# Spreading the conditioning steps of a two-block model differently over two neighbouring stages

## What was changed

In each of the "mla" units 1, 2 and 3 the steps tied to pieces 5 and 6 go from three to two each (eight steps in a unit become six). The six steps so taken away are tied to pieces 1, 3, 3, 4, 4 and 5 of unit 0 of "out1". The total stays 128 steps in eight groups. The seventh group now ends in "mla" unit 3 at a later place in the list, so that its sum over partitions falls in unit 0 of "out1" instead of "mla" unit 3; the wait of TensorE ahead of "out1" is lowered by one to match.

```diff
 _units += [("cq", i, range(8)) for i in (1, 2)] + [("diff", i, (0, 1, 2, 3, 4, 9, 10, 11, 12, 13)) for i in range(4)]
-_units += [("mla", i, (4, 5, 5, 5, 6, 6, 6, 7)) for i in (1, 2, 3)] + [("out1", 1, range(8))]
+_units += [("mla", i, (4, 5, 5, 6, 6, 7)) for i in (1, 2, 3)]
+_units += [("out1", 0, (1, 3, 3, 4, 4, 5)), ("out1", 1, range(8))]
...
                 n = COUNT["mla"] - 1
-                te.wait_ge(s_acol, 7)
+                te.wait_ge(s_acol, 6)
                 mla(0, n)
                 mla(1, n)
```

## The program it belongs to

```python
# first block, odd layer
q = (rmsnorm(c_q, q_norm) @ w_uq)           # latent attention ("mla"), 8 heads
kv = (rmsnorm(c_kv, kv_norm) @ w_ukv)
y_c = causal_mla_attention(q, k_c, v_c).reshape(B, S, MLA_WIDTH) * jax.nn.silu(mla_gate)
...
x = x + jnp.concatenate([y_c, y_d], axis=-1) @ w_out      # "out1"

# second block
sc, scc = jax.nn.silu(c), jax.nn.silu(c_ctx)
shift_x, scale_x, gate_x = jnp.split((sc @ ada_w[i] + ada_b[i])[:, None, :], 3, axis=-1)
shift_c, scale_c, gate_c = jnp.split(scc @ ada_w[i] + ada_b[i], 3, axis=-1)
```

## The kernel as it stood

| what | value |
|---|---|
| time, median of 3 runs | 2791.35 us |
| profiled execution, its own time | 2791.76 us |
| its span | 2790.1 us |
| TensorE busy | 2682.4 us (96%) |
| VectorE busy | 1749.9 us (63%) |
| ScalarE busy | 1278.6 us (46%) |
| mean DMA rate | 192 GB/s |
| granted TensorE clock, mean | 0.986 of full speed |

### Its profile

How to read it: one execution, slowest core, us unless ns; L and a number is a source line. 1 busy time by engine, 2 the same in 40 slices (tenths; PEclk the granted TensorE clock), 3 DMA queues, 4 the chain that set the end, 5 groups by cost and what they waited for, 6 DMA issues and landing times.

```text
span 2790.1 us, 47619 instructions
## 1 busy us (share of the span) xinstructions
PE 2682.4 (96%) x18449; PEld 2500.2 (90%) x18449; DVE 1749.9 (63%) x2260; ACT 1278.6 (46%) x1702; POOL 18.4 (1%) x33
## 2 busy tenths in 40 slices
PE   7999999998899799999999999999999999999997
PEld 7999889998888699999989988889999999999886
DVE  6868878786875755545557545566775555555644
ACT  5557444555545444434443344444454444444443
POOL 1000000000000000000000000000000000000000
PEclk9999999999999899999999999999999999999999
DMA  6565866764566455655568645547875555556553
GB/s 190 147 200 167 277 185 197 221 204 142 187 213 213 155 179 173 194 163 184 175 194 265 205 144 181 191 152 235 282 256 183 180 187 174 188 173 195 175 201 138
DMA packets 450706, 534.59 MB, mean 192 GB/s; under 512 B 32955, under 2 KB 343750, under 8 KB 449670
## 3 DMA queue, kind: packets, MB, share of 16 engines
q1 hardware_dynamic: 447840, 522.29, 58.5%
q0 software_dynamic: 2064, 10.11, 1.2%
q10 hardware_dynamic: 662, 0.25, 0.0%
HBM read 530.46 MB, written 2.10 MB: 191 GB/s over the span
## 4 chain that ended last, share of the span: by engine, by line
PE 80%; DVE 8%; ACT 4%; DMA 4%; DVEq 3%; issue 1%; SPq 1%; ACTq 0%
PE banks L1802 15%; PE banks L1804 14%; PE banks L1803 14%; PE banks L1813 10%; PE banks L1814 10%; PE banks L1815 10%; DVE w_lo L1197 3%; DMA w_raw<-in_ev_w_in 2%; ACT w_hi L673 1%; PE banks L2195 1%; DVEq L1188 1%; PE banks L1965 1%; ACT scr_a L794 1%; DMA w_raw<-in_od_w_in 1%; SPq L492 1%
## 5 line engine op out<-in xcount | busy, mean ns | idle before, releaser
L1197 DVE TENSOR_TENSOR w_lo<-w_raw,w_hi 128x1024 fp32r<-128x1024 f32 (+2 forms) x848 | 974.4, 1160 | 744.2 <-ACT w_hi L673 723.1
L673 ACT ACTIVATE w_hi<-w_raw 128x1024 fp32r<-128x1024 f32 (+2 forms) x848 | 842.8, 1005 | 1012.4 <-PE banks L1815 394.6
L1802 PE MATMUL banks<-act_hl,w_hi 128*128 128x256 f32 x4048 | 1169.3, 289 | 37.5 <-DVE w_lo L1197 14.2
L1803 PE MATMUL banks<-act_hl,w_hi 128*128 128x256 f32 x4048 | 1149.9, 284 | 0.0
L1804 PE MATMUL banks<-act_hl,w_lo 128*128 128x256 f32 x4048 | 1149.7, 284 | 0.0
L1802 PEld LDWEIGHTS banks<-act_hl,w_hi 128*128 128x128 f32 x4048 | 780.4, 193 | 53.9 <-issue 21.7
L1803 PEld LDWEIGHTS banks<-act_hl,w_hi 128*128 128x128 f32 x4048 | 781.0, 193 | 1.9 <-issue 0.7
L1804 PEld LDWEIGHTS banks<-act_hl,w_lo 128*128 128x128 f32 x4048 | 780.5, 193 | 0.0
L1813 PE MATMUL banks<-w_hi,act_hl 128*128 128x512 f32 (+3 forms) x1376 | 510.5, 371 | 7.9 <-DVE w_lo L1197 5.7
L1814 PE MATMUL banks<-w_lo,act_hl 128*128 128x512 f32 (+3 forms) x1376 | 509.8, 370 | 0.0
L1815 PE MATMUL banks<-w_hi,act_hl 128*128 128x512 f32 (+3 forms) x1376 | 508.7, 370 | 0.0
(11 more groups left out here) (275 smaller groups left out, 1643.7 us busy)
## 6 DMA issues: line engine op xcount, KB each, us to landing
w_raw<-in_od_w_in SPq DMA_DIRECT2D x256, 512.0 KB, 3.9
w_raw<-in_ev_w_in SPq DMA_DIRECT2D x256, 256.0 KB, 3.8
w_raw<-in_l_w_in SPq DMA_DIRECT2D x96, 512.0 KB, 4.3
w_raw<-in_l_w_in SPq DMA_DIRECT2D x128, 256.0 KB, 3.2
ada_ring<-in_ada_w SPq DMA_DIRECT2D x128, 256.0 KB, 4.3
w_raw<-in_l_w_out SPq DMA_DIRECT2D x64, 512.0 KB, 5.0
y_mix<-in_ada_w SPq DMA_DIRECT2D x128, 256.0 KB, 3.3
const_b<-in_ada_w SPq DMA_DIRECT2D x128, 256.0 KB, 4.8
```

Of the source, the lines that this page charges most:

```text
L673: last = nc.scalar.activation(dst(w_hi[:, p % RING, :]), src(w_raw[:, p % RING, :]), ACT.Copy)
L1197: last = tt(dst(w_lo[:, p % RING, :]), src(w_raw[:, p % RING, :]), dst(w_hi[:, p % RING, :]).bitcast(F32), ALU.subtract)
L1802: mm(out, hi, a[:, kt, 0:T], start=start, stop=False, skip_group_check=True)
L1803: mm(out, hi, a[:, kt, T:2 * T], start=False, stop=False, skip_group_check=True)
```

## Forecast, written ahead of the run

TensorE bounds the whole span, but VectorE the second half of each later latent-attention unit. Waits of 4.3 us plus 0.7 us of clock gave 5.0 us, with unit 3 given back: 2786.4 us, range 2783.6 to 2789.2.

## Timing with the edit

Run time stayed within half a per cent, down by 0.34%.

The changed kernel takes 2782.55 us, the median of 7 runs (2779.51 to 2784.74), against 2791.23 us for the kernel before in 7 runs (2789.81 to 2792.13): 8.7 us faster, a ratio of 0.9966 with a 95% interval of 0.9957 to 0.9976. The profiled execution took 2781.63 us.

A forecast was written before the change was run, and what follows sets the result against it.

The forecast's parts named there:

- 4.3 us of waits: Latent-attention units 1 and 2: TensorE's waits at pieces 6 and 7, 1.36 + 1.06 + 1.86 us, gained and kept.
- 0.7 us of clock: Unit 2's slow stretch, 1.45 us lost, may go, but a longer projection wait may bring one; counted as 0.7 us.
- two steps fewer bring piece 7 forward by 3 us: Later latent-attention units: two 1.5 us steps fewer on VectorE bring piece 6 forward 1.5 us, piece 7 3 us.
- forecast to cancel: Unit 3's 2.03 us gain is given back in the projection's first unit; last heads' output comes about when before.
- 8.7 us of VectorE's idle time and head start: Projection's first unit: 5.7 us idle plus 3 us earlier arrival, against 9 us of six steps, leaving 0.3 us.
- a longer wait ahead of piece 6: Projection's first unit: TensorE waits longer there, giving back the 2.03 us of unit 3.
- the DMA traffic is moved, not enlarged, and the projection's start has room for it: Loads of the moved steps, at the projection's start: no added traffic and room for it, so no term in the sum.

## Review

### Why the prediction was right in the units and wrong in the sum

The prediction said 2786.4 us, in a range of 2783.6 to 2789.2 us; the kernel takes 2782.55 us. The direction was right, and the gain, 8.7 us, is well over the 5.0 us that it summed.

**The main cause.** In each later latent-attention unit VectorE worked without a pause from the softmax to the last piece, and TensorE waited for it and for the load queue behind it. Two conditioning steps fewer per unit, and the loads of their two tiles, take these waits, summed over the three units, from 6.3 to 0.9 us. Units 1 and 2 became 2.83 and 3.04 us shorter, 5.87 us together. The second part, which the prediction didn't have: a wait of 2.14 us in the projection's second unit, and some microseconds at half clock behind it, went away. The number that shows whose they were: with GpSimd's 3 MB of loads cut to a sixteenth on both sides the change shortens the stretch from the softmax of unit 1 to the next norm by 4.79 us; with them in place by 8.40 us, so 3.6 us hang on these loads. With the loads in place the 8.40 us are 5.87 us in units 1 and 2 and 2.53 us behind them; with the loads cut, 5.84 us and a loss of 1.05 us. These are figures of one trace of each kernel.

**Units 1 and 2: 4.3 us of waits and 0.7 us of clock forecast, 5.87 us measured.** Right in kind, a little small. Of the waits 3.9 us went (4.28 us before, 0.35 after), and with them the whole slow stretch in unit 2, a clock of 0.71 over 5 us: 1.45 us. The sum had counted half of it, since a longer wait in the projection might bring such a stretch there; one did come there, but beside VectorE's own delay (below). But the step "two steps fewer bring piece 7 forward by 3 us" was told of VectorE alone, and that was half the mechanism. With one of three steps at two pieces of each unit made short (8 columns in place of 512) in the kernel before and all loads left in place, units 1 and 2 gained only 1.02 and 0.69 us, because piece 7's weights stood in the load queue behind conditioning tiles whose ring was full. Issuing these weights early gained nothing by itself (2790.12 against 2790.39 us); together with the short steps it gained 3.27 us in the two units. Why the two edits stop short of 5.87 us is read from a trace (short steps that still take 0.46 us, tiles that still stand in the queue) and not isolated. The change moves steps and tiles at once, and so loosens both holds.

**Unit 3 and the projection's unit 0: forecast to cancel, and they do.** The prediction set the six steps, 9 us, against 8.7 us of VectorE's idle time and head start, and so let the last heads' output come when it came before. It does: VectorE takes it up 46.45 us after the softmax of unit 3 before the change (821.07 - 774.62 us) and 46.46 us after it (816.31 - 769.85 us). Up to the rotary sum 1.63 us are won, and 1.63 us are lost behind it. The form of the loss was another one than forecast. It was to be a longer wait ahead of piece 6. In fact the step at piece 1 sits ahead of the rotary sum; with the six steps made short the kernel had 1.07 us less up to that sum. TensorE's wait for it grew from 2.05 to 3.41 us, and 3.4 us of the records behind it are at half clock, where it ran 6 matmuls in 2 us in place of 10. This stretch makes TensorE's last product for the heads end at 816.22 us, and VectorE, with its five other steps, is free for it at 816.31 us, both about 1.6 us later behind the rotary sum than before. Making these five steps short gained nothing (20.77 against 20.75 us from the rotary sum to the last mixing step), since TensorE was as late; what they cost without the slow stretch no run shows. That the two amounts cancel to 0.01 us is in part luck: the 9 and 8.7 us are VectorE's time alone, and TensorE's slow stretch happened to be as long as VectorE's delay.

**The step that failed: the sum gave no term to anything behind the projection's first unit, on the ground that "the DMA traffic is moved, not enlarged, and the projection's start has room for it".** What happened there was worth 2.53 us from the last mixing step to the next norm, and 3.6 us by the pair with the loads cut; without it the time would have been about 2785 us, inside the range. The ground is not false, since TensorE had no wait for a load in the projection's first unit. But the traffic was weighed as an amount, and the place where it was already too dense, in unit 1 of the projection, was left out. There the kernel before moved 364 GB/s from 826 to 838 us and 384 GB/s from 840 to 846 us, and lost 2.14 us of waiting and then clock: the trace before the change showed both, at 840 us. The second miss is one of size, the 0.7 us for the clock in unit 2 that came out as 1.45 us. The Trainium skill, in "DMA: Bandwidth & Descriptors", section "Issuing engines are not separate DMA queues", says that transfers of different issuing engines run on the same 16 DMA engines and interleave. The trace agrees: from 824 to 840 us GpSimd's queue took 54.8% of the engines' time and the weights' queue 34.2%, and a weight load took 12.7 us to land, 6.4 us with GpSimd's loads cut.

**Why the wait went with the change** is read from two traces and was not isolated by a run. The 3 MB start when VectorE ends the last mixing step, and piece 3 of the next unit is loaded behind that. Before, TensorE started piece 6 at 824.17 us, 0.05 us after the mixing step ended. After, a group's sum over partitions had moved into this unit, 1.7 us on TensorE just ahead of piece 5:

```profile
816.05 0.95 PE L1966 MATMUL banks<-ones,acc_x 128*128 128x1 f32 x8
816.86 1.03 PE L1966 MATMUL banks<-ones,acc_c 128*128 128x1 f32 x8
```

Piece 6 starts at 820.62 us, 1.27 us after the mixing step ended (818.12 + 1.23 = 819.35 us). So TensorE comes 1.2 us later to piece 3, measured from the burst's start. And the load landed sooner. The load queue's issue of it and ScalarE's copy behind it, before the change and after:

```profile
825.28 0.37 SPq L492 DMA_DIRECT2D w_raw<-in_l_w_out  x1
...
837.86 1.06 ACT L673 ACTIVATE w_hi<-w_raw 128x1024 fp32r<-128x1024 f32 x1 [9.49 <-DMA w_raw<-in_l_w_out]
```

```profile
820.51 0.37 SPq L493 DMA_DIRECT2D w_raw<-in_l_w_out  x1
...
831.90 1.06 ACT L674 ACTIVATE w_hi<-w_raw 128x1024 fp32r<-128x1024 f32 x1 [7.23 <-DMA w_raw<-in_l_w_out]
```

12.6 us from issue to copy before, 11.4 us after. 1.2 + 1.2 us cover the 2.14 us. The traces with other edits fit: the kernel before with short steps in the units, with piece 7's load early, and with both, all with GpSimd's loads whole, took 12.6 to 12.9 us and waited 2.15 to 2.48 us; the changed kernel with short steps in the projection took 11.6 us and had no wait. Why the load lands 1.2 us sooner after the change stays open. As far as the prediction goes, this gain is luck: nothing in it spoke of that place.

### What to carry to other kernels

Where work is spread thin over a pipeline, look for two lists that it occupies at once: here each step held VectorE and, by its tile in a shared load queue, the weights behind it, and loosening one alone gave a fraction of the gain. A wait already in the trace next to the place of a change belongs in the sum with a term of its own, even if the change doesn't touch what causes it: a shift of a microsecond between two engines can make or remove it, with the slow clock behind it. Move work into idle time by its place and not only by its amount: the one step ahead of a sum that TensorE waits for cost about a microsecond, while shortening the five in the gap gained nothing. And read such a zero with care: two engines came to the same point within 0.1 us, so that relieving one alone could show no gain.

### What the runs showed of the hardware

A wait of TensorE in this kernel can cost more than its own length, and by the wait alone one can't say when. The wait of 2.14 us at piece 3 was followed by a clock of 0.72 over 6 us; in the trace with GpSimd's loads cut, wait and slow stretch were gone, together 4.08 us. In unit 2 of the kernel before, a wait of 1.86 us was followed by a clock of 0.50 from 757 to 759 us. Ahead of the rotary scores the waits of 3.41 and 2.37 us in the changed kernel and in its version with short steps in the projection were followed by 3.4 us at half clock. A wait of 2.05 us at the same place, in the kernel before and in the versions of it that kept that wait, was followed by none. In the kernel before with short steps in the units the half-clock stretch came earlier: from 796 to 798 us the clock was 0.50, behind idle times of 1.50 and 0.26 us and ahead of the rotary wait, which was only 0.28 us.
